# Six norms of a two-block transformer kernel: the first two or three products behind each are multiplied tile by tile side by side, part of the sums of squares moves ahead, and GpSimd leaves the norms

## The chip, the core and the metric

The kernel runs on one core of a Trainium2 chip. The metric is the device time of one execution in microseconds (us), as the median of several runs. The engines are named as the profile names them: PE (TensorE, matrix products), DVE (VectorE), ACT (ScalarE), POOL (GpSimd) and SP (SyncE, which only issues DMAs here).

## The reference, cut to what matters

The input is 256 tokens of width 1024 and a context of 256 tokens. The first block has two layers, and in the first of them the context is carried along; the second block has two layers over the 256 tokens. What stands around the change is always the same shape: a residual sum, an RMS norm over the 1024 features, and a product of the normed tokens with a weight matrix.

```python
def _rms_norm(x, g):
    y = xf * lax.rsqrt(jnp.mean(xf * xf, axis=-1, keepdims=True) + EPS)
    return (y * g).astype(x.dtype)

def _modulate(x, g, shift, scale):
    return _rms_norm(x, g) * (1 + scale) + shift
...
        hx = hx + gx1 * yx
        hx = hx + gx2 * _mlp(_modulate(hx, norm2_g[i], sx2, cx2), mlp_w1[i], mlp_w2[i])
...
        x = x + mixed @ w_out[l]
        x = x + conv_ffn(rmsnorm(x, ffn_norm[l]), w_up[l], conv_w[l], conv_b[l], w_down[l])
```

## The kernel before

The program is a list of units, and every engine walks through that list in order, in a loop of its own; semaphores tie the loops together. A unit is one bank of results: a projection (`tok`), a hidden tile of an MLP (`relu2`) or of the convolution network (`conv`), a product that is added to the residual (`resid`), a norm (`stat`), a table turned round (`flip`), rows of the modulation vectors (`ada_row`). PE fills bank `u % 8`, raises `bank_filled`, and whoever empties it raises `bank_drained` of that bank. PE may open unit u only once unit u - 8 is drained.

Every float32 product is made of three, since each operand is split into a high part and a low part (`AT[:, 0]` and `AT[:, 1]` for the normed tokens, `parts[.., 0]` and `parts[.., 1]` for the weights): high x high, high x low, low x high. One product over the 1024 features is 8 tiles (kt) of 3 matmuls, for each half of the bank: 48 matmuls of 256 columns in a bank, or 24 of 512 columns where the units are wide.

Weights come in chunks of 128 x 1024. SP loads them into six `raw` slots. ACT copies a chunk to its high part (`high_parts`, L1245), DVE subtracts to get its low part (`low_parts`, L1062); for one half of `w_up` POOL does that. There are four slots of `parts`, so two panels of 256 weight columns. `plan()` says behind which unit a chunk is split: `x.splits`. ACT and DVE do the splits of a unit after the unit's own work, at the end of the loop's body. In particular, a chunk whose slot comes free with the last `resid` ahead of a norm is given to the norm's unit:

```python
        while put_at + 2 < c.users[0] and units[put_at + 1].kind in ("stat", "apply", "prep"):
            put_at += 1
...
        units[at].splits.append(c)
```

So the list has these splits at the norms: for the n1 norm of layer 0 both chunks of the second panel; for the n1 norm of layer 1 the second chunk of the second panel; for the n2 norm of layer 1 and the two ffn norms both chunks of the second panel. Before the change the n2 norm of layer 0 had none, because `flip` units stood ahead of it.

A norm runs thus. ACT squares the tiles of H as the residual units are drained; POOL adds some of them (`SQ[:, 0]`), PE sums the rest over the partitions with a matrix of ones (`sums_of`, L2060); ACT takes Ln (L1349) and Exp (L1357), DVE one Newton step of three instructions (L1654 to L1658). Then for each tile kt: DVE scales (L1797), ACT writes the high part (L1374, or L1369 and L1245), and the low part is written by DVE for even kt (L1050, or L1048) and by POOL for odd kt (L1048). PE waits tile by tile (`tile_normed`). Three norms are 512 columns wide (n1 and n2 of layer 0, n1 of layer 1), three are 256 wide (n2 of layer 1, ffn of both layers of the second block). The second block's attention norms are not made this way: there the products run on the raw tokens (`prep`, `latent`) and are scaled afterwards.

## Time and profile before

| what | value |
|---|---|
| median of 3 runs | 1842.12 us (1841.23 to 1848.15) |
| the profiled execution's own time | 1842.97 us |
| its span in the trace | 1841.2 us |
| PE busy with matmuls | 1713.1 us, 93% |
| DVE, ACT, POOL busy | 1061.7, 842.6, 221.5 us |
| chain that ended last | PE 84%, DVE 7%, DMA 3%, ACT 3% |

The engines' busy times overlap. PE is the engine whose work lies end to end; the 128 us in which it does nothing are the start of the program, waits in the attention stages, and the norms. "Clock" is the clock granted to PE as a share of full speed: 1.00 is 2.4 GHz and 0.50 is 1.2 GHz. A float32 sum over ones counts as two PE instructions in the trace and as one in the listings of order.

### The profile page before, as it was taken

To read this page: it belongs to the slowest core of one execution; us is meant where nothing else is said; L and a number is where in the kernel's file an instruction comes from. 1 tells how busy PE (TensorE), PEld (TensorE's weight loads), DVE (VectorE), ACT (ScalarE), POOL (GpSimd) and SP (SyncE) were. 2 spreads that over 40 slices of the span, in tenths; PEclk is the share of its full clock that TensorE was granted. 3 is DMA by queue.
4 is the path that set the end of the run, shared out by engine and by line. 5 is a ranking of instruction groups with operands and counts; after the bars stand their busy time and mean duration, and the time that the engine had idled before them with its cause. 6 is when DMAs were issued, how large, how long until landed. Compare 5 with 4: busy or idle time off the path is not lost.

```text
span 1841.2 us, 31203 instructions
## 1 busy us (share of the span) xinstructions
PE 1713.1 (93%) x12144; PEld 1501.3 (82%) x12144; DVE 1061.7 (58%) x1950; ACT 842.6 (46%) x1585; POOL 221.5 (12%) x175
## 2 busy tenths in 40 slices
PE   3799989899999998998689999998999999989998
PEld 1596557688888877995589999967999898689998
DVE  1616654744444435438556666775878657568775
ACT  1427762523232334226444445674645456745443
POOL 3300002100000022210010001002312200033321
PEclk9899999999999998999889999999999999999999
DMA  9425663433333323327346665522666546046663
GB/s 290 137 72 184 217 196 103 118 100 92 103 92 103 91 86 110 115 70 228 101 132 183 182 183 160 155 70 69 184 180 180 145 127 193 20 126 177 180 184 92
DMA packets 406257, 254.50 MB, mean 138 GB/s; under 512 B 8448, under 2 KB 405024, under 8 KB 406112
## 3 DMA queue, kind: packets, MB, share of 16 engines
q1 hardware_dynamic: 404576, 248.80, 46.2%
q0 software_dynamic: 1536, 3.71, 0.8%
q8 instruction: 98, 1.61, 0.4%
q14 instruction: 47, 0.39, 0.1%
HBM read 251.36 MB, written 1.11 MB: 137 GB/s over the span
## 4 chain that ended last, share of the span: by engine, by line
PE 84%; DVE 7%; DMA 3%; ACT 3%; issue 2%; POOL 1%; SPq 0%; DVEq 0%; ACTq 0%; POOLq 0%
PE bank L2049 69%; PE bank L2150 3%; PE bank L2161 2%; PE bank L2084 2%; DMA raw<-ada_w 2%; PE bank L2171 2%; DVE WORK L1797 2%; PE bank L2028 2%; PE bank L2060 1%; DVE parts L1062 1%; PE bank L2177 1%; ACT parts L1245 1%; PE bank L2145 1%; PE bank L2186 1%; PE bank L2090 1%
## 5 line engine op out<-in xcount | busy, mean ns | idle before, releaser
L2049 PE MATMUL bank<-AT,parts 128*128 128x256 f32 (+1 forms) x4704 | 691.8, 309 | 23.4 <-DVE AT L1050 9.7
L2049 PEld LDWEIGHTS bank<-AT,parts 128*128 128x128 f32 x4704 | 640.6, 193 | 73.3 <-issue 25.2
L1062 DVE TENSOR_TENSOR parts<-raw,parts 128x1024 fp32r<-128x1024 f32 (+1 forms) x324 | 443.8, 1395 | 172.8 <-ACT parts L1245 172.3
L1245 ACT ACTIVATE parts<-raw 128x1024 fp32r<-128x1024 f32 (+1 forms) x368 | 368.8, 1041 | 326.1 <-PE bank L2049 315.1
L2049 PE MATMUL bank<-HID,parts 128*128 128x256 f32 (+1 forms) x2592 | 401.2, 317 | 9.1 <-DVE HID L1698 9.1
L2049 PEld LDWEIGHTS bank<-HID,parts 128*128 128x128 f32 x2592 | 368.7, 193 | 39.9 <-DVE HID L1698 9.7
L2049 PE MATMUL bank<-parts,AT 128*128 128x256 f32 x2112 | 269.8, 290 | 20.0 <-DVE AT L1050 13.7
L2049 PEld LDWEIGHTS bank<-parts,AT 128*128 128x128 f32 x2112 | 262.9, 197 | 25.6 <-issue 12.2
L1062 POOL TENSOR_TENSOR parts<-raw,parts 128x1024 fp32r<-128x1024 f32 x44 | 105.9, 2407 | 510.5 <-ACT parts L1245 510.5
L1245 ACT ACTIVATE TOK<-bank 128x512 f32<-128x512 f32 (+2 forms) x160 | 71.3, 487 | 153.2 <-PE bank L2049 127.1
L1930 DVE SCALAR_TENSOR_TENSOR H<-bank,MOD,H 128x256 f32<-128x256 f32 x120 | 52.6, 480 | 152.9 <-PE bank L2049 152.9
L1197 POOL TENSOR_TENSOR WORK<-WORK 128x512 f32<-128x512 f32 (+1 forms) x32 | 44.3, 1385 | 670.1 <-ACT WORK L1277 465.1
L1915 DVE TENSOR_TENSOR PR<-PR 128x512 f32<-128x512 f32 x48 | 33.2, 692 | 120.6 <-ACT PR L1476 120.6
L1476 ACT ACTIVATE PR<-bank 128x512 f32<-128x512 f32 x48 | 28.7, 597 | 156.6 <-PE bank L2049 156.6
L1541 ACT ACTIVATE PR<-bank,PAR 128x256 f32<-128x256 f32 x88 | 44.9, 561 | 111.1 <-PE bank L2049 111.1
L2161 PEld LDWEIGHTS bank<-CON,PR 128*128 128x128 f32 x384 | 44.2, 148 | 59.8 <-issue 56.0
L2161 PE MATMUL bank<-CON,PR 128*128 128x128 f32 x384 | 62.4, 295 | 23.5 <-DVE PR L1876 17.5
L2084 PE MATMUL bank<-raw,CS 128*32 128x256 f32 x768 | 55.1, 412 | 30.5 <-DMA raw<-ada_w 18.4
L1424 ACT ACTIVATE PR<-bank,NM 128x256 f32<-128x256 f32 (+1 forms) x128 | 73.5, 579 | 11.6 <-DVE NM L1691 10.6
L2084 PEld LDWEIGHTS bank<-raw,CS 128*32 128x32 f32 x768 | 22.1, 115 | 52.4 <-issue 44.1
L1988 DVE SCALAR_TENSOR_TENSOR PR<-bank,PAR,PR 128x255 f32<-128x255 f32 x88 | 38.4, 478 | 37.0 <-ACT PR L1541 36.6
L1245 ACT ACTIVATE HID<-PR 128x512 fp32r<-128x512 f32 x70 | 43.6, 624 | 22.5 <-DVE PR L2008 20.6
(195 smaller groups left out, 1341.4 us busy)
## 6 DMA issues: line engine op xcount, KB each, us to landing
raw<-mlp_w SPq DMA_DIRECT2D x128, 512.0 KB, 4.2
raw<-ada_w SPq DMA_DIRECT2D x96, 512.0 KB, 4.7
raw<-w_up SPq DMA_DIRECT2D x88, 512.0 KB, 4.6
raw<-w_in SPq DMA_DIRECT2D x32, 512.0 KB, 4.5
raw<-w_down SPq DMA_DIRECT2D x32, 512.0 KB, 4.5
raw<-odd_w_in SPq DMA_DIRECT2D x24, 512.0 KB, 3.9
raw<-w_out SPq DMA_DIRECT2D x16, 512.0 KB, 4.8
raw<-even_w_in SPq DMA_DIRECT2D x12, 512.0 KB, 5.5
```

Source lines behind the costliest of these rows:

```text
L1062: ng.tensor_tensor(chunk_part(c, 1), chunk_raw(c), chunk_part(c, 0).bitcast(F32), ALU.subtract)\
L1197: ins = nc.gpsimd.tensor_tensor(SQ[:, 0, 0:x.width], SQ[:, 0, 0:x.width], SQ[:, kt, 0:x.width], ALU.add)
L1245: return nc.scalar.activation(o, i, ACT.Copy)
L1424: nc.scalar.activation(PR[:, soft.nm % 4, 0:j["keys"]], b[:, 0:j["keys"]], ACT.Exp, bias=nb, scale=query_root(j) if j["kind"] == "M" else ...
L1541: ins = nc.scalar.activation(o[:, i, :], b[:, i * N:(i + 1) * N], ACT.Identity, bias=par("conv_b", c), scale=par("conv_w", 3 * c + 1))
L1797: ins = V.scalar_tensor_tensor(norm_dst(x, kt, v * N, (v + 1) * N), norm_src(x, kt, x.width)[:, v * N:(v + 1) * N], s, RSTD[:, x.n % 2, v ...
L1930: ins = V.scalar_tensor_tensor(h, b[:, v * N:(v + 1) * N], MOD[:, (1 if x.key[1] == "odd_w_out" else x.layer), x.gate * KT + kt, g:g + 1], ...
L1988: step(V.scalar_tensor_tensor(o[:, i, 1:N], b[:, i * N:i * N + N - 1], par("conv_w", 3 * (c + i)), o[:, i, 1:N], ALU.mult, ALU.add))
L2049: ins = MM(out, stay, move, start=kt == 0 and i == 0, stop=kt == kts - 1 and i == 2)
L2084: last = MM(bank[GW * j:GW * j + GW, x.u % BANKS, 0:PW], CS[:, kt, :], exact(x, kt, 0, PW), start=kt < GROUPS, stop=kt >= KT - GROUPS, til ...
L2150: last = MM(b[:, 0:x.job["keys"]], q, key, start=True, stop=True)
L2161: last = nc.tensor.transpose(b[:, o:o + P], PR[:, s.nm % 4, t * P:(t + 1) * P], ident)
```

## The change

In the six norms every low part is now made by DVE. In the wide norms an odd tile is scaled in one DVE instruction of 512 columns, and ACT applies scale and shift before it copies the high part. POOL no longer splits `w_up` chunks either. The first units behind a norm are multiplied side by side: three of them in the wide norms (the third two tiles behind), two in the narrow ones (`one_and_half`). PE asks at each unit's first tile for its bank and for all its weights. A bank of two halves is first opened by a matmul with a zero matrix Z. Of the sums of squares, all but the last one or two tiles are taken inside the last residual unit. The six `dil` flips stand behind the n2 statistic of layer 0, and ACT drains them instead of DVE. The table for Exp and Ln is loaded right after the sines. The first `latent` product takes tiles 0 to 5 for both halves, then the sums, then tiles 6 and 7.

```diff
                 jobs += [job(kind="C" + kind, layer=0, h=h + i, b=b, keys=256) for i in range(2)]
     attention(jobs, list(ada(0, (2, 3, 4, 5))) + list(ada(1, (0, 1))))
     project_out("even_w_out", 0, 2, True)
+    norm("n2", 0, 2 * N, "norm2_g", shift=3, scale=4)
     for i in range(6):
         add("flip", ("flip", "dil", i), what="dil", i=i)
-    norm("n2", 0, 2 * N, "norm2_g", shift=3, scale=4)
...
         assert at < c.users[0]
-        c.pool = int(c.name == "w_up_2" and c.col_lo == 0)
+        c.pool = 0
         c.low = lows[c.pool]
...
+        def whole(st, kt):
+
+            return st.shift is not None and st.width == 2 * N and kt % 2
+
+        def norm_parts(st, kt):
+
+            n = 1 if whole(st, kt) else st.width // N
+            w = st.width // n
+            return [(v, st.scaled_at[kt] + v + 1, v * w, v * w + w) for v in range(n)]
+
+        def norm_low(st, kt):
+
+            for v, count, lo, hi in norm_parts(st, kt):
+                nc.vector.wait_ge(norm_high, count)
                 high = AT[:, 0, kt, lo:hi].bitcast(F32)
-                if st.shift is None or kt % 2:
-
-                    ins = ng.tensor_tensor(AT[:, 1, kt, lo:hi], WORK[:, kt, lo:hi], high, ALU.subtract)
+                if st.shift is None or whole(st, kt):
+                    ins = nc.vector.tensor_tensor(AT[:, 1, kt, lo:hi], WORK[:, kt, lo:hi], high, ALU.subtract)
                 else:
-                    ins = ng.scalar_tensor_tensor(AT[:, 1, kt, lo:hi], WORK[:, kt, lo:hi],
-                                                  MOD[:, st.layer, st.shift * KT + kt, v:v + 1], high,
-                                                  ALU.add, ALU.subtract)
-            ins.then_inc(mod_pool_ready if kt % 2 else mod_ready, 1)
+                    ins = nc.vector.scalar_tensor_tensor(AT[:, 1, kt, lo:hi], WORK[:, kt, lo:hi],
+                                                         MOD[:, st.layer, st.shift * KT + kt, v:v + 1], high,
+                                                         ALU.add, ALU.subtract)
+            ins.then_inc(mod_ready, 1)
...
             if x.kind == "stat":
+                x.late_tiles = 0
+                if x.dst == "AT" and units[pos - 1].kind == "resid":
+                    x.late_tiles = 1 if x.width == 2 * N else 2
...
@@ -1200,9 +1203,6 @@
                             step(ins)
                         else:
                             ins.then_inc(sum_ready, 1)
-                    if x.dst == "AT":
-                        for kt in range(1, KT, 2):
-                            norm_low(pool, nc.gpsimd, x, kt)
...
+                elif k == "flip" and x.what == "dil":
+                    filled(act, x.u)
+                    copy(TAB[:, :, :].rearrange("p h u -> p (h u)")[:, x.i * 512:x.i * 512 + 512], b)\
+                        .then_inc(bank_drained[x.u % BANKS], 1)
...
+                            for v, at, lo, hi in norm_parts(x, kt):
+
+                                act.wait_ge(scaled, at)
                                 if x.shift is None:
                                     ins = copy(AT[:, 0, kt, lo:hi], WORK[:, kt, lo:hi])
-                                elif kt % 2:
-
-                                    step(nc.scalar.activation(WORK[:, kt, lo:hi], WORK[:, kt, lo:hi], ACT.Identity,
-                                                              bias=MOD[:, x.layer, x.shift * KT + kt, v:v + 1]))
+                                elif whole(x, kt):
+
+                                    for w in range(2):
+                                        step(nc.scalar.activation(WORK[:, kt, w * N:w * N + N],
+                                                                  WORK[:, kt, w * N:w * N + N], ACT.Identity,
+                                                                  bias=MOD[:, x.layer, x.shift * KT + kt, w:w + 1],
+                                                                  scale=GS[:, x.n % 2, kt, w:w + 1]))
                                     settle()
                                     ins = copy(AT[:, 0, kt, lo:hi], WORK[:, kt, lo:hi])
...
-                        exp_set = False
+                        act.preload_act_table_set("natural_log_exp_and_others")
...
+                        if x.dst == "AT" and whole(x, kt):
+                            V.tensor_tensor(WORK[:, kt, :], H[:, kt, :], RSTD[:, x.n % 2, :], ALU.mult)\
+                                .then_inc(scaled, 1)
+                        for v in range(0 if x.dst == "AT" and whole(x, kt) else parts):
...
-                        if x.dst == "AT" and kt % 2:
-                            norm_low(dve, V, x, kt - 1)
+                        if x.dst == "AT" and kt:
+                            norm_low(x, kt - 1)
+                    if x.dst == "AT":
+                        norm_low(x, KT - 1)
...
+            def weights_ready(x):
                 for c in x.chunks:
 
                     if c.direct:
                         landed(pe, c)
                     else:
                         pe.wait_ge(low_ready[c.pool], c.low + 1)
...
+            def open_bank(x):
+
+                MM(bank[:, x.u % BANKS, :], Z[:, :], chunk_part(x.chunks[0], 0)[:, 0:512], start=True, stop=False)
+
+            def columns_of(x):
+                return range(1) if x.wide else range(2)
+
+            def side_by_side(x, y, z):
+
+                for i in range(KT + 2):
+                    for of, kt in ((x, i), (y, i), (z, i - 2)):
+                        if kt == 0:
+                            bank_free(of)
+                            weights_ready(of)
+                        if kt == 0 and of.kind == "tok":
+                            open_bank(of)
+                        if 0 <= kt < KT:
+                            for c in columns_of(of):
+                                last = column_product(of, c, kt, of.kind != "tok")
+                            if kt == KT - 1:
+                                last.then_inc(bank_filled, 1)
+
+            def one_and_half(x, y):
+
+                for of in (x, y):
+                    bank_free(of)
+                    weights_ready(of)
+                open_bank(x)
+                for kt in range(KT):
+                    for c in range(2):
+                        last = column_product(x, c, kt, False)
+                    if kt == KT - 1:
+                        last.then_inc(bank_filled, 1)
+                    if kt % 2:
+                        column_product(y, 0, kt // 2)
+                for kt in range(KT // 2, KT):
+                    column_product(y, 0, kt)
+                for kt in range(KT):
+                    last = column_product(y, 1, kt)
+                last.then_inc(bank_filled, 1)
...
+            first_of = {}
+            for pos, x in enumerate(units):
+                if x.kind == "stat" and x.dst == "AT":
+                    n = 3 if x.width == 2 * N else 2
+                    users = [y for y in units[pos:pos + 24] if y.kind in ("tok", "relu2", "conv")][:n]
+                    first_of[users[0]] = users
...
+                if x in together:
+                    if x in first_of:
+                        (side_by_side if len(first_of[x]) == 3 else one_and_half)(*first_of[x])
+                    continue
...
                 elif k == "latent":
-                    for i in range(2 if x.n < 2 else 1):
-                        if x.n == 0 and i == 1:
-
-                            consumed(pe, x.norm.u - BANKS)
-                            sums_of(x.norm).then_inc(bank_filled, 1)
-                        last = split_product(b[:, i * N:(i + 1) * N], x, KT, i * P, P,
-                                             lambda kt, part: AT[:, part, kt, 0:N], True, normed)
+                    if x.n == 0:
+                        open_bank(x)
+                    for tiles in ([range(6), range(6, KT)] if x.n == 0 else [range(KT)]):
...
+                        for i in range(2 if x.n < 2 else 1):
+                            last = split_product(b[:, i * N:(i + 1) * N], x, KT, i * P, P,
+                                                 lambda kt, part: AT[:, part, kt, 0:N], True, normed, tiles,
+                                                 x.n > 0, x.n > 0 or i == 1)
...
+                    after = units[(pos + 1) % len(units)]
+                    early = k == "resid" and after.kind == "stat" and after.late_tiles
                     for c, i in enumerate((x.t,) if x.wide else (0, 1)):
-                        last = split_product(b[:, c * N:c * N + w], x, kts, i * P, P,
-                                             lambda kt, part: act_in[:, part, kt, lo:lo + w], True,
-                                             (lambda kt: resid_wait(pe, x, kt)) if k == "resid" else normed)
+                        for tiles in ([range(6), range(6, KT)] if early == 1 else [range(kts)]):
+                            if early == 1 and tiles[0] or early == 2 and c == 1:
+
+                                bank_free(after)
+                                sums_of(after, summed_tiles(after)[:-early])
+                            last = split_product(b[:, c * N:c * N + w], x, kts, i * P, P,
+                                                 lambda kt, part: act_in[:, part, kt, lo:lo + w], True,
+                                                 (lambda kt: resid_wait(pe, x, kt)) if k == "resid" else normed, tiles)
```

Three places in the order. First PE around the n2 norm of layer 1, whose two users are the first two `relu2` units; before:

```order
L2049 MATMUL bank<-AT,parts 128x256 x2
L2060 MATMUL bank<-WORK,ones 128x256 [waits sum_ready,bank_drained1]
L2060 MATMUL bank<-WORK,ones 128x256 [waits squares_ready] x4
L2049 MATMUL bank<-AT,parts 128x256 [waits low_ready_vector,mod_ready,bank_drained2]
L2049 MATMUL bank<-AT,parts 128x256 x2
L2049 MATMUL bank<-AT,parts 128x256 [waits mod_pool_ready]
```

and now:

```order
L2060 MATMUL bank<-AT,parts 128x256 x2
L2071 MATMUL bank<-WORK,ones 128x256 [waits squares_ready,bank_drained1]
L2071 MATMUL bank<-WORK,ones 128x256 [waits squares_ready]
L2109 MATMUL bank<-parts,Z 128x512 [waits bank_drained3,low_ready_vector,bank_drained2]
L2060 MATMUL bank<-AT,parts 128x256 [waits mod_ready]
L2060 MATMUL bank<-AT,parts 128x256 x2
```

Three of the five sums have moved up into the residual unit, and the first instruction behind the sums now waits for the banks of both units and for the weights of both.

Second, DVE in the same norm, now; the two rows of L1062 are the low parts of the second unit's two chunks:

```order
L1805 SCALAR_TENSOR_TENSOR WORK<-H,GS,RSTD 128x256
L1050 SCALAR_TENSOR_TENSOR AT<-WORK,MOD,AT 128x256 [waits norm_high]
L1805 SCALAR_TENSOR_TENSOR WORK<-H,GS,RSTD 128x256
L1050 SCALAR_TENSOR_TENSOR AT<-WORK,MOD,AT 128x256 [waits norm_high] x2
L1062 TENSOR_TENSOR parts<-raw,parts 128x1024 [waits high_ready,chunk_in4]
L1062 TENSOR_TENSOR parts<-raw,parts 128x1024 [waits high_ready,chunk_in5]
L1925 TENSOR_TENSOR PR<-PR 128x512 [waits bank_drained2]
```

They stand behind the norm's last low part, as they did before; nothing moved there but the odd tiles' low parts, which came from POOL.

Third, ACT at the end of the n2 norm of layer 0, now (TAB is the table that the flips fill; before, these six stood on DVE ahead of the norm, and the row of parts ahead of the statistic):

```order
L1373 ACTIVATE WORK<-WORK,MOD,GS 128x256
L1245 ACTIVATE AT<-WORK 128x512 [waits astep]
L1245 ACTIVATE parts<-raw 128x1024 [waits bank_filled,chunk_in1]
L1245 ACTIVATE TAB<-bank 128x512 [waits bank_filled] x6
L1245 ACTIVATE ADR<-bank 128x256 [waits bank_filled] x2
```

The flips are drained behind the norm's last high part and behind one chunk of weights.

## Rows read from the trace of the kernel before

**Rows 1.** The waits of the matmul queue: for what, us in total, times, longest.
```profile
PE bank L2049 <- DVE AT L1050: 23.4, 12, 6.4
```

**Rows 2.** Stretches (from:to, length): busy us (count) by engine, clock, DMA share, GB/s.
```profile
335.00:340.00 5.00, 2.90 (x9) 1.46 (x9) 4.96 (x12) 4.27 (x12) 3.21 (x4) 1.00 0.20 48
353.00:680.00 327.00, 327.00 (x1447) 270.82 (x1446) 140.84 (x187) 98.03 (x127) 9.40 (x5) 1.00 0.34 98
936.00:940.00 4.00, 0.62 (x3) 0.65 (x3) 3.46 (x8) 1.75 (x5) 0.36 (x1) 0.69 0.00 0
950.00:1100.00 150.00, 150.00 (x1248) 149.81 (x1247) 89.70 (x103) 66.05 (x79) 0.00 (x0) 1.00 0.64 182
1337.20:1459.80 122.60, 121.95 (x1010) 121.25 (x1011) 92.12 (x111) 61.18 (x82) 28.86 (x12) 1.00 0.61 175
```

**Rows 3.** Timeline of PE alone: start us, length us, line, count, idle before.
```profile
73.51 22.71 PE L2049 MATMUL bank<-parts,AT 128*128 128x256 f32 x173 [0.85 <-POOL AT L1048]
...
705.05 28.19 PE L2049 MATMUL bank<-parts,AT 128*128 128x256 f32 x219 [0.51 <-POOL AT L1048]
```

**Rows 4.** Timeline of all engines, norm n1 of layer 0.
```profile
59.16 1.67 DVE L1797 SCALAR_TENSOR_TENSOR WORK<-H,GS,RSTD 128x256 f32<-128x256 f32 x4
...
61.54 2.61 DVE L1797 SCALAR_TENSOR_TENSOR WORK<-H,GS,RSTD 128x256 f32<-128x256 f32 x4
...
73.30 2.37 DVE L1062 TENSOR_TENSOR parts<-raw,parts 128x1024 fp32r<-128x1024 f32 x2 [1.70 <-ACT parts L1245]
```

**Rows 5.** Timeline, norm n2 of layer 0.
```profile
314.58 5.32 PE L2100 MATMUL bank<-TOK,CON 128*128 128x512 f32 x12
...
322.51 0.69 ACT L1349 ACTIVATE LNV<-bank,eps 128x512 f32<-128x512 f32 x1 [6.09 <-PE bank L2060]
...
324.75 0.69 DVE L1656 TENSOR_TENSOR LNV<-LNV,RSTD 128x512 f32<-128x512 f32 x1
...
338.88 0.42 ACT L1245 ACTIVATE AT<-WORK 128x256 fp32r<-128x256 f32 x1
...
352.16 0.60 ACT L1476 ACTIVATE PR<-bank 128x512 f32<-128x512 f32 x1 [3.37 <-PE bank L2049]
```

**Rows 6.** Timeline, norm n1 of layer 1.
```profile
684.30 2.92 PE L2060 MATMUL bank<-WORK,ones 128*128 128x512 f32 x6
...
687.36 0.69 ACT L1349 ACTIVATE LNV<-bank,eps 128x512 f32<-128x512 f32 x1
...
705.17 1.23 DVE L1062 TENSOR_TENSOR parts<-raw,parts 128x1024 fp32r<-128x1024 f32 x1 [1.70 <-ACT parts L1245]
```

**Rows 7.** Timeline, norm n2 of layer 1.
```profile
932.43 2.71 PE L2060 MATMUL bank<-WORK,ones 128*128 128x256 f32 x10
...
944.32 1.99 ACT L1245 ACTIVATE parts<-raw 128x1024 fp32r<-128x1024 f32 x2
...
945.46 2.36 DVE L1062 TENSOR_TENSOR parts<-raw,parts 128x1024 fp32r<-128x1024 f32 x2 [1.14 <-ACT parts L1245]
...
955.71 0.60 ACT L1476 ACTIVATE PR<-bank 128x512 f32<-128x512 f32 x1 [3.27 <-PE bank L2049]
```

**Rows 8.** Timeline, first ffn norm.
```profile
1273.52 2.40 PE L2060 MATMUL bank<-WORK,ones 128*128 128x256 f32 x10 [1.50 <-POOL WORK L1197]
...
1284.64 1.99 ACT L1245 ACTIVATE parts<-raw 128x1024 fp32r<-128x1024 f32 x2
...
1286.74 2.58 DVE L1062 TENSOR_TENSOR parts<-raw,parts 128x1024 fp32r<-128x1024 f32 x1 [2.12 <-ACT parts L1245]
...
1295.60 1.02 ACT L1541 ACTIVATE PR<-bank,PAR 128x256 f32<-128x256 f32 x2 [1.55 <-PE bank L2049]
```

**Rows 9.** Timeline, second ffn norm.
```profile
1640.62 2.57 DVE L1062 TENSOR_TENSOR parts<-raw,parts 128x1024 fp32r<-128x1024 f32 x1 [2.11 <-ACT parts L1245]
...
1649.47 1.02 ACT L1541 ACTIVATE PR<-bank,PAR 128x256 f32<-128x256 f32 x2 [1.05 <-PE bank L2049]
```

**Rows 10.** Timeline, third product of the second block's first layer.
```profile
1144.49 5.72 PE L2049 MATMUL bank<-AT,parts 128*128 128x256 f32 x47 [0.16 <-issue]
```

More of the change, by code:

```diff
@@ L2039, in exact, with split_product @@
                 return of_chunk(x, chunk_raw, kt, c0, w)
-            def split_product(out, x, kts, c0, w, other, weights_stay, ready):
-                for kt in range(kts):
+            def split_product(out, x, kts, c0, w, other, weights_stay, ready, at=None, opens=True, stops=True):
+                for kt in range(kts) if at is None else at:
                     ready(kt)
@@ L2048, in split_product, with sums_of @@
                     for i, (stay, move) in enumerate(pairs):
-                        ins = MM(out, stay, move, start=kt == 0 and i == 0, stop=kt == kts - 1 and i == 2)
-                return ins
-            def sums_of(x):
-                tiles = [0] + list(range(x.summed, KT)) if x.kts == KT else range(x.kts)
+                        ins = MM(out, stay, move, start=opens and kt == 0 and i == 0,
+                                 stop=kt == kts - 1 and i == 2 and stops)
+                return ins
+            def sums_of(x, tiles):
                 for kt in tiles:
@@ L2064, in _ @@
+            first_of = {}
[4 more added lines that the diff above has]
+                    first_of[users[0]] = users
+            together = {y for users in first_of.values() for y in users}
             for pos, x in enumerate(units):
```

81 lines of the change are left out of this document (43 added, 38 removed).

## The prediction

> **What bounds the kernel now.** I read the busy shares first, then the waits of PE, then the timeline of each norm. PE is busy 93% of the span, so a change counts by what it does to PE's waits. Of the waits that the trace names, the longest in total is PE's for the low parts of normed tokens [rows 1], and that is the wait at which the change aims. Between the norms PE has no gap: in [rows 2] it is busy 150.00 of 150 us in the MLP of layer 1, at 1248 matmuls, so 0.120 us for one of 256 columns; the 1447 in 327 us of the wide MLP make 0.226 us for one of 512. What a norm delays is therefore paid in full, and what it saves is kept.
>
> A wait also slows what follows. After 4 us with 0.62 us of matmuls the clock's mean is 0.69, in the stretch that begins at 936 [rows 2], and the burst behind a norm starts at half speed: 219 matmuls took 28.19 us [rows 3] where 219 x 0.120 are 26.3. So a burst that begins slow costs 1.9 us more.
>
> **What PE waits for after the change.** The three products of a wide norm (call them x, y, z) would fill the time in which tiles arrive. But PE asks for the weights of each unit ahead of its first tile, and it is one queue: what it waits for there stops x too. The low parts of the second panel are made by DVE behind the norm, before and now: 73.30 to 75.67 in the first norm [rows 4], 705.17 to 706.40 [rows 6], 945.46 to 947.81 [rows 7], to 1289.32 [rows 8], to 1643.19 [rows 9]. Before, x ran tile by tile under the norm, and y waited little or not. Now x waits with y. So I work out for each norm when the second panel is ready (R), and when the last unit of the group is filled, against before. A unit's end before is 0.1 us ahead of the first row that drains it, or is counted from [rows 3].
>
> **Terms that recur.**
> - *POOL out of the norm.* Four scalings take 1.67 us alone and 2.61 us beside POOL [rows 4]. A pair of tiles took 3.3 us; now DVE needs two scalings and two low parts (4 x 0.42) and two instructions of 512 columns at 0.69, as L1656 [rows 5], some 3.0 us with their overlap. Four pairs: 1.3 us less in each wide norm. A narrow one gains four low parts on DVE and loses the slow scalings: I take +0.3 for n2 of layer 1 and 0 for ffn; bounds -1 and +1.
> - *Early sums.* Sums of 512 columns cost 0.44 us an instruction, 5.32/12 in the flips, which have the same shape [rows 5], so the two tiles that move ahead, four instructions, make the last residual product 1.8 us later. Before, they ran while that product was drained and squared: the statistic starts 3.06 us behind the product [rows 6], and that stretch stays, since the last square is waited for all the same. So the statistic comes 1.8 us later. With 256 columns ten instructions take 2.40 [rows 8]; six are 1.4 us. In [rows 8] the ten waited 1.50 us for POOL, which was busy with a weight chunk; that wait goes, so there it cancels to 0.
> - *Opening a bank*: one matmul of 512, 0.23 us. Alternating between two halves of a bank I price at 0, as the matmuls now load new weights each time too.
> - *The next panel.* x, y and z now end close together, and the panel after them is split only when x is filled: 3.5 us from ACT's start to the second low part [rows 7], plus 0.6 for draining x. In the n1 norm of layer 1 that is 4.1 us, and PE has 24 matmuls (2.9 us) left: 1.2 us of waiting. In ffn ACT's and DVE's convolution steps come first, some 5.4 us (estimate), against 39 matmuls, 4.7: 0.7. Elsewhere it is covered.
>
> **The norms one by one.**
> - *n1, layer 0*: R = 75.67 - 1.3 = 74.4. It is z's panel here, so 36 of 144 matmuls run before. Then 108 x 0.120 + 0.2 + 1.9 = 15.1: end 89.5. Before: 73.51 + 123 x 0.120 + 1.9 = 90.2. **-0.7**.
> - *n2, layer 0*: weights are ready, banks are not. x, y and z use the banks of the first three flips, and ACT drains those behind its last high part, which ended at 339.30 [rows 5]. The flips no longer stand ahead of the statistic: product end 314.6 + 1.8, + 3.06 = 319.4 instead of 322.51, 3.1 earlier. ACT is through at 339.3 - 3.1 - 1.3 = 334.9, + 1.0 for the chunk (half of 1.99 in [rows 7]), + 0.6 for a flip = 336.5. Then 72 x 0.226 + 1.9 = 18.2: end 354.7, against 352.1. **+2.6**.
> - *n1, layer 1*: R = 706.40 + 1.8 - 1.3 = 706.9, with only 6 of 144 done: y is the unit that waits. 138 x 0.120 + 0.5 + 1.9 = 19.0: end 725.9. Before: 705.05 + 123 x 0.120 + 1.9 = 721.7. +4.2, and 1.2 for the next panel: **+5.4**.
> - *n2, layer 1*: R = 947.81 + 1.4 + 0.3 = 949.5, with nothing done. 96 x 0.120 + 0.2 + 1.9 = 13.6: 963.1 against 955.6. **+7.5**.
> - *ffn, first*: the low parts took 2.58 us each beside POOL [rows 8]; alone the pair takes 2.36, and from ACT's start to the last one 3.5 instead of 4.7. R = 1289.32 - 1.2 = 1288.1; + 13.6 = 1301.7 against 1295.5, + 0.7: **+6.9**.
> - *ffn, second*: R = 1643.19 - 1.2 = 1642.0; 1655.6 against 1649.4, + 0.7: **+6.9**.
>
> Together +28.6. *Elsewhere*: PE lacks 0.65 us of 122.6 in the w_up stages [rows 2], which wait for low parts made beside POOL; over both layers at most -1.2. In the `latent` product the sums start after 36 matmuls instead of 24, 1.4 later plus 0.2, and the third product already waited 0.16 us for weights that DVE splits behind that chain [rows 10]; some 0.4 of waiting for late tiles goes: +1.2 in the first layer, 0 in the second. The table load was covered (the last sum ended with it) and brings 0. The sum is +28.6, so 1842.97 + 28.6 = 1871.6 for the profiled execution's own time; the median lies 0.85 lower: **1871 us**.
>
> **Two rules weighed.** *The clock.* At 335 to 340 us the clock stood at 1.00 with PE busy 2.90 of 5 us [rows 2], so n2 of layer 0 resumes at full speed today, and my 1.9 there is a new cost. The Trainium skill, page "TensorE: Matmul & The Clock Gate", section "What's actually happening", has the throttled clock as the default that activity releases; that speaks against one long wait in place of short ones, and by it the term stays, while without it the sum is 26.7.
>
> *POOL.* DVE's low part took 2.58 us beside POOL's and 1.18 alone [rows 7, 8], and PE lacks only 0.65 us in 122.6, so the sum gives 1.2. The Trainium skill, page "SBUF — State Buffer", section "Who interferes with whom", says that a DVE instruction with two SBUF inputs contends with a POOL instruction that reads SBUF. By that rule alone, 1.4 us back for each of 44 chunks would be 62 us of DVE, and none of it PE's.
>
> **Rivals.**
> 1. *The interleave works as named* (faster). It needs the second panel's low parts, and in n2 of layer 0 nothing more, before the first tile is ready; that is the point which decides. Then n1 of layer 0 would start at 61.6 and end 19.9 later, -8.7; n1 of layer 1 -6.4; the narrow norms -1 to -2 each; n2 of layer 0 stays +2.6: about 1825. For it: only the first tile would have to wait, and the chunks have landed. Against it: the listing has both L1062 behind the norm, on an in-order queue.
> 2. *The delay is smaller.* The slow clock is the same lost time as before, the norms run 1 us shorter on a free DVE: 2 us off each of six, 1859.
> 3. *The delay is larger.* After R the ring of four slots starts empty and the panel behind costs 2 us more in five norms, or a slow burst lasts twice as long: 1882.
> 4. *No change*: the late starts fall into slack that I took for PE's. The MLP's 150.00 of 150 speaks against it: 1842.
>
> **How the numbers follow.** My sum 0.80, rival 1 0.04, rival 2 0.06, rival 3 0.08, rival 4 0.02. The range goes from rival 2 to rival 3, 1859 to 1882; it leaves out rivals 1 and 4 and the far halves of 2 and 3. A measurement of this kernel tells about 0.5% (9 us) from no change: faster 0.04, same 0.02, slower 0.94.
>
> **What would show it.** In the profile after: in the narrow norms PE stands from the last sum to the second L1062 behind the norm, some 12 us, and L2109 is the instruction that waits; in n1 of layer 1 six matmuls, then the same; in n2 of layer 0 L2060 waits for ACT's TAB. POOL has no work in the norms. If the matmuls of the first unit follow the tiles instead, I have misread the queue. If the waits are there and the total is off, it is the clock, the next panel, or the early sums.

## The result: 1.5% slower, and the profile after

The changed kernel takes 1870.88 us (median of 4 runs, 1867.99 to 1873.68), the one before 1841.67 us beside it. The ratio is 1.0153, 95% interval 1.0135 to 1.017. Its profiled execution took 1868.79 us, with a span of 1867.0 us.

First the waits of PE in the changed kernel (the columns of [rows 1]: us in all, times, longest).

```profile
PE bank L2109 <- DVE parts L1062: 55.7, 6, 12.5
...
PE bank L2060 <- ACT TAB L1245: 10.8, 1, 10.8
PE bank L2060 <- DVE AT L1050: 9.2, 2, 5.0
PE bank L2071 <- ACT WORK L1277: 7.6, 5, 1.7
PE bank L2060 <- DVE parts L1062: 4.7, 4, 1.8
```

Beside the line of [rows 1] the kernel before had two more for normed tiles:

```profile
PE bank L2049 <- POOL AT L1048: 8.8, 13, 0.9
PE bank L2049 <- DVE AT L1048: 8.7, 3, 4.4
```

L2109 opens a bank, and it is the first instruction behind the demand for a unit's weights. It stands for 55.7 us in six waits, all for a weight chunk's low part. The waits for normed tiles, 40.9 us before (23.4, 8.8 and 8.7), have shrunk to 9.2, which was the aim; only the first tiles of two wide norms are left, and the other norms' wait for the first tile now lies inside a longer wait. The new wait is larger than what it replaced.

Then stretches of the changed kernel (columns of [rows 2]).

```profile
335.00:340.00 5.00, 2.65 (x6) 2.15 (x7) 3.57 (x12) 4.97 (x11) 0.00 (x0) 0.50 0.40 100
950.00:1100.00 150.00, 139.27 (x1136) 139.01 (x1137) 89.68 (x112) 65.42 (x82) 0.00 (x0) 0.95 0.57 162
1360.10:1482.70 122.60, 122.60 (x1024) 122.60 (x1024) 90.71 (x125) 61.32 (x82) 0.00 (x0) 1.00 0.61 175
```

The 150 us that were full in [rows 2] now hold the wait of n2 in layer 1. From 335 to 340 us the clock is at 0.50, where it was 1.00. The w_up stage is full, where PE lacked 0.65 us.

Then the timeline at four norms of the changed kernel: n1 and n2 of layer 0, n1 of layer 1, the first ffn.

```profile
72.36 2.36 DVE L1062 TENSOR_TENSOR parts<-raw,parts 128x1024 fp32r<-128x1024 f32 x2 [0.32 <-ACT parts L1245]
74.86 0.77 PE L2109 MATMUL bank<-parts,Z 128*128 128x512 f32 x1 [7.36 <-DVE parts L1062]
...
319.57 0.69 ACT L1353 ACTIVATE LNV<-bank,eps 128x512 f32<-128x512 f32 x1 [1.28 <-PE bank L2071]
...
335.24 0.63 ACT L1245 ACTIVATE AT<-WORK 128x512 fp32r<-128x512 f32 x1
335.77 1.04 ACT L1245 ACTIVATE parts<-raw 128x1024 fp32r<-128x1024 f32 x1
336.72 3.01 ACT L1245 ACTIVATE TAB<-bank 128x512 f32<-128x512 f32 x6
337.35 22.99 PE L2060 MATMUL bank<-AT,parts 128*128 128x512 f32 x92 [10.81 <-ACT TAB L1245]
...
694.52 0.49 PE L2109 MATMUL bank<-parts,Z 128*128 128x512 f32 x1
699.12 1.14 PE L2060 MATMUL bank<-parts,AT 128*128 128x256 f32 x6 [4.11 <-DVE AT L1050]
...
709.31 1.04 ACT L1245 ACTIVATE parts<-raw 128x1024 fp32r<-128x1024 f32 x1
710.46 1.23 DVE L1062 TENSOR_TENSOR parts<-raw,parts 128x1024 fp32r<-128x1024 f32 x1 [0.32 <-ACT parts L1245]
711.83 0.77 PE L2109 MATMUL bank<-parts,Z 128*128 128x512 f32 x1 [11.56 <-DVE parts L1062]
...
733.04 7.13 PE L2060 MATMUL bank<-parts,AT 128*128 128x256 f32 x45 [1.76 <-DVE parts L1062]
...
1294.87 1.10 PE L2071 MATMUL bank<-WORK,ones 128*128 128x256 f32 x4 [1.32 <-ACT WORK L1277]
1296.01 0.47 ACT L1353 ACTIVATE LNV<-bank,eps 128x256 f32<-128x256 f32 x1 [0.98 <-PE bank L2071]
...
1304.20 1.99 ACT L1245 ACTIVATE parts<-raw 128x1024 fp32r<-128x1024 f32 x2
1305.34 2.36 DVE L1062 TENSOR_TENSOR parts<-raw,parts 128x1024 fp32r<-128x1024 f32 x2 [0.59 <-ACT parts L1245]
1307.85 0.77 PE L2109 MATMUL bank<-parts,Z 128*128 128x512 f32 x1 [11.88 <-DVE parts L1062]
1308.41 12.69 PE L2060 MATMUL bank<-AT,parts 128*128 128x256 f32 x96
...
1321.83 3.35 PE L2060 MATMUL bank<-AT,parts 128*128 128x256 f32 x26 [0.73 <-DVE parts L1062]
```

Read it engine by engine. In n1 of layer 1 PE does the opening matmul and six more at 699.12, which is x's first tile, and then stands 11.56 us. It is released 0.14 us after DVE's L1062 at 710.46 ends; that needed ACT's split at 709.31, and ACT makes that behind its last tile. In the ffn norm PE stands 11.88 us from the last sum on, with nothing done. In n2 of layer 0 the releaser is another one: ACT's first TAB drain at 336.72.

To see where the time went, the program can be cut at rows that every kernel has: ACT's logarithm of a statistic (LNV<-bank), DVE's first and last write of H from a bank in a residual part, and the first PE transpose behind the projections. Each number below is the difference of two such start times in a kernel's trace, in us. "S" is the statistic, n1/0 is the n1 norm of layer 0, and ffn 1 and 2 are the two ffn norms.

| stage | before | after | e1 | e2 | e4 | e6 | e7 | e10 |
|---|---|---|---|---|---|---|---|---|
| n1/0: S to first transpose | 86.44 | 86.61 | 79.51 | 85.71 | 79.78 | 86.75 | 78.95 | 85.67 |
| n2/0: last residual part | 38.49 | 40.24 | 40.24 | 40.24 | 40.24 | 38.49 | 38.49 | 38.48 |
| its end to S | 7.33 | 2.42 | 2.41 | 2.41 | 2.41 | 7.32 | 2.35 | 2.36 |
| S to first residual | 62.79 | 69.42 | 68.90 | 69.11 | 57.43 | 62.80 | 57.44 | 63.33 |
| n1/1: MLP's residual parts | 299.61 | 301.35 | 301.36 | 301.36 | 301.36 | 299.61 | 299.61 | 299.61 |
| S to first residual | 227.99 | 234.36 | 224.02 | 228.23 | 222.45 | 226.40 | 222.34 | 229.16 |
| n2/1: residual part | 17.68 | 18.96 | 18.96 | 18.96 | 18.96 | 17.68 | 17.68 | 17.68 |
| its end to S | 2.15 | 2.21 | 3.03 | 2.21 | 3.03 | 2.15 | 2.15 | 2.15 |
| S to first residual | 43.69 | 49.93 | 42.22 | 42.05 | 41.94 | 42.62 | 41.92 | 41.91 |
| latent, first layer, to S | 27.25 | 28.47 | 28.47 | 28.47 | 28.44 | 27.22 | 27.22 | 27.38 |
| ffn 1: end of residual part to S | 3.90 | 2.42 | 3.24 | 2.42 | 3.25 | 2.36 | 2.36 | 2.36 |
| S to first residual | 75.00 | 79.98 | 73.72 | 71.98 | 72.35 | 73.60 | 72.40 | 72.21 |
| rest of ffn, first layer | 132.69 | 131.84 | 131.22 | 130.69 | 130.44 | 131.63 | 131.43 | 131.33 |
| ffn 2: S to first residual | 75.57 | 81.04 | 72.34 | 71.99 | 72.35 | 72.88 | 72.43 | 72.39 |
| rest of ffn, second layer | 133.12 | 130.70 | 130.44 | 130.68 | 130.44 | 130.51 | 131.44 | 131.44 |

Three things in such a table differ without a reason in the code. Stages made of attention alone differ by 1 to 2 us (the one ahead of the first ffn norm ran 97.14, 96.83, 97.50 and 96.91 in the first four kernels, 95.75 in e3 and 97.77 in e8); a difference of that size in the row of n1/1, which holds such a stage, tells nothing. The norms' stages differ by up to 1.2: n2/1 took 43.69 before and 42.62 in e6, which has the same code there, with a mean clock of 0.78 and 0.93 over the 23 us from the statistic on, and ffn 1 took 79.98 in the changed kernel and 81.15 in e3. And the program's start, up to the first S, took 54.7 to 55.6 us in nine of the traces and 57.9 to 58.3 in four (e2, e3, e10, e11), though e7 (55.55) and e11 (58.15) are the same program up to there.

### The profile page after: what moved, and what is told of

Its sections match the earlier page's. It is cut to its first block, busy times and chain, and to the rows that moved or that the text cites. A ratio compares the mean times of both kernels' runs of the same rounds, so it can differ in the third digit from the quotient of the medians.

```text
span 1867.0 us, 31108 instructions
## 1 busy us (share of the span) xinstructions
PE 1699.8 (91%) x12155; PEld 1497.6 (80%) x12155; DVE 1043.2 (56%) x2001; ACT 842.0 (45%) x1575; POOL 88.0 (5%) x95
## 4 chain that ended last, share of the span: by engine, by line
PE 84%; DVE 8%; ACT 4%; DMA 2%; issue 2%; SPq 0%; DVEq 0%; ACTq 0%
PE bank L2060 69%; PE bank L2243 3%; PE bank L2254 3%; PE bank L2173 2%; DVE parts L1062 2%; DMA raw<-ada_w 2%; PE bank L2264 2%; PE bank L2039 2%; PE bank L2071 1%; ACT parts L1245 1%; PE bank L2270 1%; ACT WORK L1373 1%; PE bank L2238 1%; PE bank L2279 1%; DVE WORK L1805 1%
## 5 line engine op out<-in xcount | busy, mean ns | idle before, releaser
L2060 PE MATMUL bank<-AT,parts 128*128 128x256 f32 (+1 forms) x4704 | 681.0, 307 | 13.7 <-ACT TAB L1245 10.8
L1062 DVE TENSOR_TENSOR parts<-raw,parts 128x1024 fp32r<-128x1024 f32 (+1 forms) x368 | 435.0, 1214 | 138.0 <-ACT parts L1245 137.7
L2060 PE MATMUL bank<-parts,AT 128*128 128x256 f32 x2112 | 264.8, 288 | 10.9 <-DVE AT L1050 9.2
L1430 ACT ACTIVATE PR<-bank,NM 128x256 f32<-128x256 f32 (+1 forms) x128 | 73.5, 580 | 12.0 <-DVE NM L1698 11.1
L2109 PE MATMUL bank<-parts,Z 128*128 128x512 f32 x11 | 6.6, 601 | 55.7 <-DVE parts L1062 55.7
L1933 DVE TENSOR_TENSOR H<-bank,H 128x512 f32<-128x512 f32 x32 | 22.1, 690 | 59.4 <-PE bank L2060 59.4
```

What stands on the lines that cost most here:

```text
L1062: ng.tensor_tensor(chunk_part(c, 1), chunk_raw(c), chunk_part(c, 0).bitcast(F32), ALU.subtract)\
L1430: nc.scalar.activation(PR[:, soft.nm % 4, 0:j["keys"]], b[:, 0:j["keys"]], ACT.Exp, bias=nb, scale=query_root(j) if j["kind"] == "M" else ...
L2060: ins = MM(out, stay, move, start=opens and kt == 0 and i == 0, stop=kt == kts - 1 and i == 2 and stops)
```

## The experiments

**e1_split_ahead: the wait's cause taken away.** ACT splits a norm's chunks ahead of the logarithm, DVE ahead of its wait for it, and both leave them out at the end of the norm's unit.

```diff
+                    if x.dst == "AT":
+                        high_parts(x)
...
+                    if x.dst == "AT":
+                        low_parts(dve, V, x, 0)
```

> The changed kernel with one thing moved: the weight chunks that stand at a norm are split ahead of it (ACT behind the last square, DVE ahead of its wait for the statistic), not behind its last tile. My theory (PE's delay is the wait for the second panel's low parts, because the interleaved units ask for all their weights first): the waits at the five norms go, n2 of layer 0 stays, about 1828 us (1822 to 1835), that is some 40 below the changed kernel and 14 below the one before. Rival, the interleave itself is slow (banks opened, halves alternating, slow clock): still over 1855.

Measured: 1825.78 us (1824.6 to 1832.29), ratio to before 0.9924 (0.9897 to 0.995). The same products in the same interleave, with their weights there in time, are 45 us faster than the changed kernel by the medians. Three of the five executions took 1824.6 to 1825.8 us and two about 1832; the profiled one took 1831.86, and by the spans of the two traces the gain is 36.9 us. The size is thus known to some 8 us only, and the cause does not hang on it. Its timeline at n2 of layer 1:

```profile
929.34 1.99 ACT L1245 ACTIVATE parts<-raw 128x1024 fp32r<-128x1024 f32 x2
930.51 2.36 DVE L1062 TENSOR_TENSOR parts<-raw,parts 128x1024 fp32r<-128x1024 f32 x2 [1.75 <-ACT parts L1245]
...
933.02 0.77 PE L2113 MATMUL bank<-parts,Z 128*128 128x512 f32 x1 [2.64 <-DVE parts L1062]
...
935.82 19.36 PE L2064 MATMUL bank<-AT,parts 128*128 128x256 f32 x137 [2.04 <-DVE AT L1050]
```

The low parts now lie ahead of the first tile, and from it on PE runs without a gap. Of the 12.5 us wait 2.64 are left, and they end before the first tile is there, for which PE waits another 2.04. The price stands in the table: the statistic comes 0.8 us later (3.03 for 2.21).

**e2_apart: the interleave alone taken out.**

```diff
-            together = {y for users in first_of.values() for y in users}
+            together = set()
```

> The changed kernel with the interleave taken out alone: each first unit behind a norm is multiplied by itself again, tile by tile, and asks for its own weights only. My theory: the second panel's low parts come as late as before but only the second unit needs them, so what is left is n2 of layer 0 (+2.6), the early sums and latent (+4), less POOL's share (-3): about 1846 us (1840 to 1852). Rival, the norms are longer for another reason than the interleave (DVE now does POOL's low parts, the early sums, the flips): 1860 or more.

Measured: 1837.14 us (1835.72 to 1839.37), ratio 0.9977 (0.9965 to 0.9988). So the interleave with its late weights costs 34 us, more than the whole loss, and the rest of the change is 4 us faster than before, not 4 slower. I had mis-sized that rest by 9 us. The table shows where: S to first residual fell by 3.0 and 3.6 us in the ffn norms, the stages behind them by 2.0 and 2.4, and n2 of layer 1 went from 43.69 to 42.05, of which 1.07 can be the clock, since e6 has 42.62 with the code of before. At n2 of layer 1 PE started three times before, and has one burst in e2_apart:

```profile
939.38 0.98 PE L2049 MATMUL bank<-AT,parts 128*128 128x256 f32 x3 [4.24 <-DVE AT L1050]
940.67 2.97 PE L2049 MATMUL bank<-AT,parts 128*128 128x256 f32 x12 [0.31 <-POOL AT L1048]
944.09 28.86 PE L2049 MATMUL bank<-AT,parts 128*128 128x256 f32 x225 [0.45 <-POOL AT L1048]
```

```profile
947.96 32.00 PE L2060 MATMUL bank<-AT,parts 128*128 128x256 f32 x240 [4.18 <-DVE AT L1050]
```

Without POOL a narrow norm brings a tile each 0.73 us (the low parts at 1300.11 and 1300.84 of the changed kernel's ffn norm), and PE needs 6 x 0.120 = 0.72 us for one unit's matmuls of it. Nothing is left there for an interleave to fill.

**e3_late_sums: the early sums alone taken out.**

```diff
-                    x.late_tiles = 1 if x.width == 2 * N else 2
+                    x.late_tiles = 0
```

> The changed kernel without the early sums: all tiles are summed behind the last residual product, as before. My theory: the statistic comes 1.8 us earlier at the two wide norms and 1.4 at the three narrow ones, since the last square is waited for all the same: 7.8 us less, 1863 us (1860 to 1866). Rival, the early sums pay for themselves: 1870 or more.

Measured: 1864.54 us (1858.05 to 1866.82), ratio 1.0119 (1.0087 to 1.0151): 6.3 us less. In its trace the residual parts are back at 38.49, 299.61 and 17.68 us, and the way from there to the statistic is no longer (2.36 us; 2.14 in n2 of layer 1). The spans differ by 2.0 us only, since the start of e3's trace is one of the long ones (3.2 us longer) and its stages behind a statistic are up to 1.2 longer; what shows the cost is the five residual parts, 7.3 us together. The early sums move work into PE's full stretch and buy nothing.

**e4_both: and the flips drained early.** On top of e1, ACT empties the six flip banks right behind the statistic's exponential.

```diff
+                    if x.key == ("stat", "n2", 0):
+                        for i in range(6):
+                            drain_dil(index[("flip", "dil", i)])
```

> e1_split_ahead, and the six flips of the table behind the statistic are drained by ACT between the statistic and the norm's first tile. My theory: in n2 of layer 0 x, y and z no longer wait for the banks, its 72 matmuls of 512 columns start with the tiles near 326 and end near 344 instead of 356: 11 us less than e1, about 1817 us (1811 to 1823). Rival, the drains delay the norm's high parts by as much as they free (six of 0.6 us): within 3 us of e1.

Measured: 1816.36 us (1813.8 to 1819.71), ratio 0.9868 (0.9836 to 0.99). Its timeline at n2 of layer 0:

```profile
316.13 0.88 DVE L1817 SCALAR_TENSOR_TENSOR WORK<-H,GS,RSTD 128x256 f32<-128x256 f32 x2
...
317.66 0.60 ACT L1245 ACTIVATE TAB<-bank 128x512 f32<-128x512 f32 x1 [0.26 <-PE bank L2201]
318.16 0.90 ACT L1390 ACTIVATE AT<-WORK,MOD 128x256 fp32r<-128x256 f32 x2
...
319.72 25.66 PE L2072 MATMUL bank<-AT,parts 128*128 128x512 f32 x110 [0.23 <-DVE AT L1050]
```

The wait of 10.81 us is one of 0.23. The drains do hold ACT's first high part back (318.16, with the scaled tile begun at 316.13).

**e9_flips_early: the same on the changed kernel alone,** the late split left as it is.

> The changed kernel with one thing moved: ACT drains the six flips of the table between the statistic of n2 and its first tile, not behind its last. The late split stays. Theory: in n2 of layer 0 the units wait for banks and for nothing else, so the stretch from statistic to first residual product goes from 69.4 to the 57.4 us of e4_both, whatever the other norms do: 12 less, 1859 us (1856 to 1862). Rival, the gain in e4_both needed the early split as well: 1868 or more.

Measured: 1857.41 us (1855.15 to 1859.78), ratio 1.0087 (1.0069 to 1.0106). S to first residual is 57.42 us, as in e4_both. In n2 of layer 0 the banks are the whole matter, and the split is in the other norms.

**e5_norms_only and e6_chunks_to_dve: POOL's two jobs apart.** e5 makes DVE do all low parts of normed tiles and leaves out the rest of the change but for the earlier table load; e6 changes one line of the kernel before.

```diff
-        c.pool = int(c.name == "w_up_2" and c.col_lo == 0)
+        c.pool = 0
```

> Of the change only this: DVE makes all low parts of normed tiles and POOL none. The units behind a norm are multiplied one by one, the sums stand behind the last product, the flips ahead of the statistic, latent as before, and POOL keeps its weight chunks. In my forecast this was worth 1.3 us in each of three wide norms and nothing in narrow ones: 1837 us. By the traces of e2_apart the narrow norms give 1.6 each as well, so I now expect about 1833 us (1829 to 1837). Rival, the gain seen in e2_apart comes from the weight chunks that left POOL, not from the norms: within 2 us of the kernel before.

> The kernel before with one number changed: the 44 weight chunks that POOL split are split by DVE; the norms stay on both engines. Expected from the traces: 1.5 us at each ffn statistic, which waited for POOL, 1.2 at the second panel's low parts behind each, and 2.0 to 2.4 in each layer's w_up stage, 10 us in all: about 1831 us. My forecast gave this 1.2 us outside the norms and 2.4 in them: 1837. Rival, DVE becomes the bound in the w_up stages: 1842 or more.

Measured: e5 1836.44 us (1832.33 to 1838.41), ratio 0.9967 (0.9956 to 0.9978); e6 1829.48 us (1827.4 to 1831.47), ratio 0.9936 (0.9924 to 0.9948), with before at 1842.12. Both gains are real and the weight chunks are the larger one: 12.6 us, of which my forecast had 6.6: 1.2 in w_up, 1.2 at each R of the ffn norms, and 1.5 at each of their statistics, which the expectation above leaves out. The timeline of e5 at the first ffn norm, where POOL still has its chunk:

```profile
1271.87 2.40 PE L2070 MATMUL bank<-WORK,ones 128*128 128x256 f32 x10 [1.51 <-POOL WORK L1200]
...
1283.69 2.41 POOL L1062 TENSOR_TENSOR parts<-raw,parts 128x1024 fp32r<-128x1024 f32 x1 [11.96 <-ACT parts L1245]
1284.60 2.58 DVE L1062 TENSOR_TENSOR parts<-raw,parts 128x1024 fp32r<-128x1024 f32 x1 [1.54 <-ACT parts L1245]
```

and that of e6:

```profile
1268.36 2.52 PE L2060 MATMUL bank<-WORK,ones 128*128 128x256 f32 x10
...
1280.75 2.36 DVE L1062 TENSOR_TENSOR parts<-raw,parts 128x1024 fp32r<-128x1024 f32 x2 [1.16 <-ACT parts L1245]
```

Two low parts on DVE alone take less than one beside POOL's, and the sums no longer wait. In the table e6 has 1.54 us at each ffn statistic, 1.40 and 2.69 behind it, and 1.06 and 2.61 in the rest of the layers, 10.8 us together; the other places have the code of before.

**e8_wide_only:** e4 with interleave and early split behind the wide norms alone.

> e4_both with the interleave and the early split kept behind the three wide norms alone; behind the narrow ones the first two units are multiplied one by one and the chunks are split behind the norm. Theory: without POOL in it a narrow norm brings a tile each 0.8 us and one unit's six matmuls take 0.7, so nothing is left to fill, and the early split delays the statistic by 0.8: 3 us faster than e4_both, about 1813 us. Rival, the interleave helps in narrow norms too: slower than e4_both by 3 or more.

Measured: 1813.18 us (1811.54 to 1814.38), ratio 0.9844 (0.9831 to 0.9857). The medians differ by 3.2 us as expected, with ranges that overlap; in the traces the three narrow statistics come 0.8 us earlier, and their stages are as short (41.90, 71.99 and 71.98 us).

**e7_best:** e8 without early sums, latent as before.

> e8_wide_only without the early sums and with latent as before. Theory: the early sums only lengthen the last product (1.75 us wide, 1.28 narrow, 7.3 in all, as the stages of e3_late_sums show) and latent costs 1.2: 8 us faster than e8_wide_only, about 1805 us. Rival, they pay once the rest is mended: 1813 or more.

Measured: 1804.72 us (1802.88 to 1808.29), ratio 0.9801 (0.9786 to 0.9816), 2.0% faster than the kernel before and 66 us faster than the changed one. Its waits of PE:

```profile
PE bank L2072 <- DVE AT L1050: 14.4, 4, 6.3
...
PE bank L2072 <- DVE AT L1048: 8.1, 3, 4.0
...
PE bank L2072 <- DVE parts L1062: 1.8, 1, 1.8
```

The opening matmul, L2121 here, waits 0.6 us in all for a low part, where it waited 55.7. What is left for tiles, 22.5 us, are seven waits of up to 6.3 us, and six of them, 22.4 us, are for a norm's first tile.

**e10_best_apart: the interleave priced with its operands there.** It is e7 without the interleave, and with the chunks split behind each norm again, which nothing needs early then. The line on the interleave:

```diff
-            together = {y for users in first_of.values() for y in users}
+            together = set()
```

> e7_best with no interleave at all and the chunks split behind each norm, flips drained early, sums late, latent as before. It prices the interleave where its operands are there in time: by the stages of e2_apart and e5_norms_only against e7_best, 6.8 us in n1 of layer 0, about 5 in n2 of layer 0, 5 to 6 in n1 of layer 1, nothing in the narrow norms: about 1822 us (1818 to 1825). Rival, most of the gain of e7_best is the mended order and not the interleave: 1812 or less.

Measured: 1827.18 us (1824.97 to 1828.47), ratio 0.9926 (0.9911 to 0.9941). I was 5 us too low, and the time lies outside my range: the interleave with its early split is worth 22.5 us by the medians. By the stages it is 6.7 in n1 of layer 0, 5.9 in n2, 6.8 in n1 of layer 1, and nothing in the narrow norms, 19.4 in all, where I had 17 to 18. Of the 22.2 us between the two spans, 2.3 lie in the program's start (57.87 against 55.55 us) and 1.0 in the attention stage ahead of the first ffn norm, neither of which the interleave touches; so about 19 us is the price to keep. Its timeline at n2 of layer 0 shows what the interleave fills:

```profile
326.37 0.93 PE L2068 MATMUL bank<-AT,parts 128*128 128x512 f32 x3 [0.23 <-DVE AT L1050]
328.13 0.96 PE L2068 MATMUL bank<-AT,parts 128*128 128x512 f32 x3 [0.83 <-DVE AT L1048]
329.52 0.96 PE L2068 MATMUL bank<-AT,parts 128*128 128x512 f32 x3 [0.43 <-DVE AT L1050]
331.25 0.97 PE L2068 MATMUL bank<-AT,parts 128*128 128x512 f32 x3 [0.76 <-DVE AT L1048]
...
337.48 12.75 PE L2068 MATMUL bank<-AT,parts 128*128 128x512 f32 x55 [0.76 <-DVE AT L1048]
```

Three matmuls of one unit take 0.96 us and not 3 x 0.226 = 0.68, and between two tiles PE still waits. One such matmul's record is 0.39 us long in a full stretch too, where the next starts 0.227 us behind it; so 0.16 of the 0.28 us is the end of the third, which lies under no other here, and the other 0.11 is between the first and the second, which start 0.34 us apart.

**e11_three_drains:** e7 with three flips drained early and three late.

> e7_best, but only the three flips whose banks x, y and z take are drained ahead of the norm's tiles in n2 of layer 0, the other three behind them. In e4_both the last three drains end 2 us after the first scaled tile is ready, and PE runs without a gap from its first tile on. Theory: that burst starts 1.5 us earlier, 1803 us, seen in the stage (57.4 to about 56). Rival, the other three banks are then late for the units behind: stage unchanged or longer, 1805 or more.

Measured: 1803.08 us (1801.45 to 1805.11), ratio 0.9797 (0.9781 to 0.9812). The stage fell from 57.44 to 56.70 us, half of the 1.5 expected. That stage took 57.42 to 57.45 in the four kernels with six early drains, so the step is likely real, but the medians alone could not tell it. ACT's first high part did come 1.5 us earlier (4.14 us behind the statistic, 5.64 in e7). PE could not use it all: it is busy with rows of the modulation vectors (L2185) until 6.97 us behind the statistic and goes on without a wait, where e7 waited 0.23 and 0.15 us more.

## Why the prediction was right, step by step

The time, 1870.88 us, is the 1871 forecast, and the mechanism is the one forecast: e1, e2 and e9 confirm it from both sides. That the two agree to 0.1 us is luck. The profiled execution took 1868.79 us where the sum had 1871.6, the spans differ by 25.8 us where the sum had 28.6, and the terms were off in opposite directions: 0.9, 0.9 and 2.7 us too low in the three wide norms, and too high by 3.7 in the two ffn norms together, by 2.1 in w_up and by 1.6 in stages that I took as unchanged.

- *PE waits for the second panel, in one queue*: right. The waits of 11.56, 12.48 and 11.88 us stand where the text put them, with six matmuls done in n1 of layer 1 and none in the narrow norms. e1 removes their cause, and 37 us (spans) to 45 us (medians) go.
- *POOL out of the norm, -1.3 in each wide norm*: too large. From the statistic to the end of ACT's last high part it was 16.80, 16.79 and 16.77 us before and 16.33, 16.30 and 16.65 now, so 0.5, 0.5 and 0.1 us less.
- *n1, layer 0, -0.7*: +0.2 by the table. PE resumed at 74.86 instead of 74.4, though the statistic came 0.5 earlier in this trace (54.98 against 55.46): the missing 0.8 of POOL's term.
- *n2, layer 0, +2.6*: +1.75 - 4.91 + 6.63 = +3.5. The mechanism, banks behind ACT's TAB drains, is shown by e9. The flips' drains began 17.15 us behind the statistic (336.72 against 319.57), where the text had 16.5: again POOL's term.
- *n1, layer 1, +5.4*: +1.74 for the early sums (1.8 forecast) and +6.37 behind the statistic, +8.1 in all. Two terms were too small. POOL out of the norm gave 0.1 for R: from the statistic, which ACT takes up at 692.76, to the last low part it is 710.46 + 1.23 - 692.76 = 18.93 us, against 706.40 - 687.36 = 19.04 [rows 6]. The -1.3 came from the pace of pairs, and that is 3.12 us now for 3.3, 0.7 in four pairs at most; and DVE also makes the last tile's low part itself. And the next panel cost 1.76 us, not 1.2. The last microsecond is within what attention stages differ by.
- *n2, layer 1, +7.5*: +1.28 + 0.06 + 6.24 = +7.6.
- *ffn, +6.9 twice*: +1.28 - 1.48 + 4.98 = +4.8, and with 5.47 for the second +5.3. Together these are the largest mis-sized term. POOL's two jobs cost PE more behind the ffn statistic than the 1.2 us that I took: the chunks 1.40 and 2.69 (e6), the normed tiles 0.55 and 0.99 more (e5: 74.45 and 74.58 us where before had 75.00 and 75.57).
- *w_up, at most -1.2*: -0.85 and -2.42, so -3.3. I had read PE's slack in one stretch and taken it for the whole stage. Of the two rules weighed, that on POOL says only what DVE gets back; the size for PE came from neither the rule (62 us of DVE) nor my stretch, but from e6: 12.6 us by the medians, 10.8 of it in the stages that the chunks touch. The Trainium skill, page "SBUF — State Buffer", section "Who interferes with whom", agrees with the durations here: 2.58 us beside POOL, 1.18 without.
- *latent, +1.2*: +1.22, and +0.1 in the second layer.
- *A slow burst costs 1.9*: about right, but not a constant. The 96 matmuls behind an ffn statistic are 11.5 us at full speed. In the first ffn norm they took 12.69 us in the changed kernel, 14.43 in e1 and 13.06 in e4, and in the second of the changed kernel 13.75. The mean clock over such stretches was 0.89, 0.78, 0.88 and 0.82, and each length times its clock comes to 11.2 to 11.5 us: the same work, and the clock came back sooner or later. In n2 of layer 0 the 92 matmuls behind the wait took 22.99 us where 92 x 0.226 are 20.8, so the new cost that I had there is 2.2 us, and the sum without it, 26.7, is nearer to the spans' 25.8 by chance only. At the resumption in n2 of layer 0 the clock was 0.50, as the Trainium skill, page "TensorE: Matmul & The Clock Gate", section "What's actually happening", would have it after a long idle stretch.
- *Rivals.* The interleave as named needed exactly the condition that the text gave; with it met, in e1, the time is 1825.78 where rival 1 had about 1825. That it fits so well is luck as well: e1's trace lies 11.1 us below the one before, not 17, and by the table n1 of layer 1 gave 2.2 us where rival 1 had 6.4, and n2 of layer 1 cost 0.7 where it had a gain of 1 to 2. Rival 2 needed about 17 us between the spans, and they differ by 25.8. Rival 3 needed 2 us more for the next panel in five norms, and PE waited 1.76, 0.73 and 0.73 us for it in three, or slow bursts that cost 3.8 us and not 1.9, and the two ffn bursts and that of n2 of layer 0 cost 1.2, 2.2 and 2.2. Rival 4 fell with the waits' size.

What stays open: why the program's start takes 55 us in some traces and 58 in others, why POOL's leaving gave 0.5 us in two wide norms and 0.1 in the third, and what decides how soon the clock comes back in a burst.

## What to carry to other kernels

An interleave of units is worth the gaps between the tiles that they share, less the wait for the last operand that any of them needs. Look first at when the second unit's weights and banks are ready on the other engines' queues, since a wait in a queue stops all units behind it. And price the gap: here a wide norm left PE without work for 1.2 us of each pair of tiles (0.43 + 0.76 in e10), a narrow one for 0.8 us in all (0.31 + 0.45 in n2 of layer 1, before) and for none once POOL was out of DVE's way.

## What the runs showed of the hardware that I had not expected

Taking 44 weight chunks from POOL, which worked in parallel, and giving them to DVE made the kernel 12.6 us faster (e6), though DVE then did all of it: DVE's low part takes 1.18 us alone and 2.58 us beside POOL's 2.41, so that two chunks took 2.58 us on both engines together and 2.36 on DVE by itself.

The interleave does not only fill gaps, it also brings the clock back. These are stretches of e10, tile by tile in n1 of layer 0 and of layer 1:

```profile
64.00:75.00 11.00, 7.06 (x22) 5.00 (x22) 9.17 (x19) 9.18 (x18) 0.00 (x0) 0.50 0.00 0
...
691.00:702.00 11.00, 7.06 (x22) 5.00 (x22) 9.09 (x19) 9.18 (x19) 0.00 (x0) 0.50 0.34 114
```

and this is e7 in n1 of layer 0, from 6 us behind its first tile on:

```profile
69.00:80.00 11.00, 11.00 (x93) 10.96 (x92) 3.66 (x9) 3.57 (x7) 0.00 (x0) 1.00 0.00 0
```

With 0.4 to 0.7 us of waiting at each tile PE worked at 0.50 of the clock for the whole 11 us. The seven waits between its tiles are 3.9 us in all, so what the interleave is worth, 6.7 us in that norm, is more than the idle time that it fills. The clock is not the whole of it: in n2 of layer 0 e10 had the full clock (1.00 from 326 to 337.4 us) with waits as long, 4.4 us in all, and the interleave was worth 5.9. There the three matmuls of a tile, issued right behind a wait, took the 0.96 us shown above. How much of the 6.7 is the clock no run separates.
